# A two-layer encoder with routed experts: turning and splitting the next expert's rows ahead of the last FFN block's transposes

### What is the reference?

```python
D_MODEL, SEQ, D_FF, N_EXPERTS, TOP_K = 1024, 256, 2816, 8, 2

def swiglu(h, w_gate, w_up, w_down):
    return (jax.nn.silu(h @ w_gate) * (h @ w_up)) @ w_down

def moe_swiglu(h, w_router, b_router, w_gate, w_up, w_down):
    logits = jnp.einsum('bsd,de->bse', h, w_router, preferred_element_type=jnp.float32) + b_router.astype(jnp.float32)
    top_val, top_idx = lax.top_k(logits, TOP_K)
    top_w = jax.nn.softmax(top_val, axis=-1)
    gates = jnp.einsum('bsk,bske->bse', top_w, jax.nn.one_hot(top_idx, N_EXPERTS, dtype=jnp.float32)).astype(h.dtype)
    y = jnp.zeros_like(h)
    for e in range(N_EXPERTS):
        y = y + gates[..., e:e + 1] * swiglu(h, w_gate[e], w_up[e], w_down[e])
    return y
```

### Which lines change?

On all three engines the gather of the next expert's rows is named before, and no longer after, the transposes of the last FFN block and the split of their result. On TensorE the eight transposes of `gather` stand ahead of the two of `hid_T`. On ScalarE `gather_hi` stands ahead of `ffn_tail` (the copy to hidT_hi), where it stood behind it and behind the first two weight units of the next expert. On VectorE `gather_lo` stands ahead of `hidT` in the same way. The first expert of a round keeps its gather in `start`. No work is added or left out.

```diff
 # ScalarE
-            def start(e, q, it, before=None):
+            def start(e, q, it, before=None, first=False):
                 u = FFN0[1] + FFN_UNITS * e
                 for k in (0, 1):
                     act_split(act, u + k, it)
-                gather_hi(e, q)
+                if first:
+                    gather_hi(e, q)
                 ffn(NSTEP * (e + 1), u, it, 1, steps=False, before=before)

             def pair(q, last):
                 it = act.snap(q * 11)
                 ffn(NSTEP, FFN0[1], it, 1, start=False)
+                gather_hi(1, q)
                 ffn_tail(NSTEP, it, 1)
                 start(1, q, it, lambda: y_rows(0, q))
                 ffn(2 * NSTEP, FFN0[1] + FFN_UNITS, it, 1, start=False)
+                if not last:
+                    gather_hi(0, act.snap(q + 1))
                 ffn_tail(2 * NSTEP, it, 1)
...
 # VectorE
-            def start(e, q, it):
+            def start(e, q, it, first=False):
                 u = FFN0[1] + FFN_UNITS * e
                 for k in (0, 1):
                     dve_split(dve, u + k, it)
-                gather_lo(e, q)
+                if first:
+                    gather_lo(e, q)
                 ffn(NSTEP * (e + 1), u, it, 1, steps=False)

             def pair(q, last):
                 it = dve.snap(q * 11)
                 ffn(NSTEP, FFN0[1], it, 1, start=False)
+                gather_lo(1, q)
                 hidT(NSTEP, NSTEP - 1, 0, it, 1)
                 start(1, q, it)
                 ffn(2 * NSTEP, FFN0[1] + FFN_UNITS, it, 1, start=False)
+                if not last:
+                    q1 = dve.snap(q + 1)
+                    gather_lo(0, q1)
                 hidT(2 * NSTEP, NSTEP - 1, 0, it, 1)
...
 # TensorE
                 steps(0, q, it)
+                gather(1, q)
                 hid_T(NSTEP, NSTEP - 1, 0, it, 1)
-                gather(1, q)
                 last_down(0, it)
                 expert_start(1, q, it)
                 steps(1, q, it)
-                hid_T(2 * NSTEP, NSTEP - 1, 0, it, 1)
                 if not last:
                     q1 = pe.snap(q + 1)
                     gather(0, q1)
+                hid_T(2 * NSTEP, NSTEP - 1, 0, it, 1)
                 last_down(1, it)
                 if not last:
                     expert_start(0, q1, pe.snap(it + 11))
```

More of the change, by code:

```diff
@@ L946, in _ @@
                 q0 = act.snap(r * (NE // 2))
-                start(0, q0, act.snap(q0 * 11))
+                start(0, q0, act.snap(q0 * 11), first=True)
                 with act.Fori(0, NE // 2 - 1) as pr:
@@ L1480, in pair @@
                 ffn(2 * NSTEP, FFN0[1] + FFN_UNITS, it, 1, start=False)
+                if not last:
+                    q1 = dve.snap(q + 1)
+                    gather_lo(0, q1)
                 hidT(2 * NSTEP, NSTEP - 1, 0, it, 1)
                 if not last:
-                    start(0, dve.snap(q + 1), dve.snap(it + 11))
+                    start(0, q1, dve.snap(it + 11))
             with dve.Fori(0, nr) as r:
                 q0 = dve.snap(r * (NE // 2))
-                start(0, q0, dve.snap(q0 * 11))
+                start(0, q0, dve.snap(q0 * 11), first=True)
                 with dve.Fori(0, NE // 2 - 1) as pr:
```

### What does the profiler show before the change?

One profiled execution on the slowest core, in us unless ns is written; L12 is line 12 of the kernel. 1 busy time (PEld: TensorE's weight loads), 2 busy tenths in 40 slices (PEclk: granted clock), 3 DMA queues, 4 the chain that ended last, 5 costly groups with the idle time before them and its releaser, 6 DMA issues. The chain is left out here.

```text
span 1970.4 us, 26004 instructions
## 1 busy us (share of the span) xinstructions
PE 1844.3 (94%) x8358; PEld 1451.7 (74%) x8358; DVE 1359.7 (69%) x1693; ACT 1101.2 (56%) x1628; POOL 175.0 (9%) x211
## 2 busy tenths in 40 slices
PE   9899999888999989999989889999999999999993
PEld 6687777676888768787777657777777777777772
DVE  5554576655555575466655558888888888889894
ACT  4445354444444445445435357777777777777772
POOL 2160003001000106100200010000000000000001
PEclk9999999999999999999999989999999999999997
DMA  9547534335555454844333269999999999999992
GB/s 324 167 129 288 171 107 150 106 119 170 172 188 182 156 181 138 312 138 141 128 128 129 78 232 360 366 363 363 360 366 363 362 361 365 364 364 362 353 363 105
DMA packets 309782, 471.61 MB, mean 239 GB/s; under 512 B 15664, under 2 KB 226480, under 8 KB 309712
## 3 DMA queue, kind: packets, MB, share of 16 engines
q1 hardware_dynamic: 296560, 422.84, 63.2%
q0 software_dynamic: 13008, 47.78, 7.0%
q10 hardware_dynamic: 144, 0.07, 0.0%
HBM read 442.31 MB, written 28.31 MB: 239 GB/s over the span
## 5 line engine op out<-in xcount | busy, mean ns | idle before, releaser
L281 DVE TENSOR_TENSOR w_lo<-raw,w_hi 128x1024 fp32r<-128x1024 f32 (+2 forms) x806 | 954.7, 1225 | 255.6 <-ACT w_hi L276 247.6
L276 ACT ACTIVATE w_hi<-raw 128x1024 fp32r<-128x1024 f32 (+2 forms) x806 | 805.8, 1047 | 269.1 <-PE ps L1519 264.1
L1517 PE MATMUL ps<-w_hi,oT_hi 128*128 128x512 f32 (+1 forms) x968 | 394.5, 408 | 24.4 <-DVE oT_lo L1464 9.8
L1519 PE MATMUL ps<-w_hi,oT_lo 128*128 128x512 f32 (+1 forms) x968 | 379.8, 392 | 0.0
L1518 PE MATMUL ps<-w_lo,oT_hi 128*128 128x512 f32 (+1 forms) x968 | 378.6, 391 | 0.0
L1517 PE MATMUL ps<-w_hi,hT_hi 128*128 128x512 f32 (+1 forms) x752 | 300.8, 400 | 24.2 <-DVE hT_lo L993 5.6
L1519 PE MATMUL ps<-w_hi,hT_lo 128*128 128x512 f32 (+1 forms) x752 | 294.7, 392 | 0.0
L1518 PE MATMUL ps<-w_lo,hT_hi 128*128 128x512 f32 (+1 forms) x752 | 294.6, 392 | 0.0
L1517 PEld LDWEIGHTS ps<-w_hi,oT_hi 128*128 128x128 f32 x968 | 183.0, 189 | 78.6 <-issue 16.4
L1519 PEld LDWEIGHTS ps<-w_hi,oT_lo 128*128 128x128 f32 x968 | 182.8, 189 | 40.1
L1518 PEld LDWEIGHTS ps<-w_lo,oT_hi 128*128 128x128 f32 x968 | 183.8, 190 | 32.1
(11 more groups left out here) (207 smaller groups left out, 1546.4 us busy)
## 6 DMA issues: line engine op xcount, KB each, us to landing
raw<-in_moe_w_gate_dram SPq DMA_DIRECT2D x176, 512.0 KB, 5.1
raw<-in_moe_w_up_dram SPq DMA_DIRECT2D x176, 512.0 KB, 6.9
raw<-in_moe_w_down_dram SPq DMA_DIRECT2D x176, 512.0 KB, 5.2
raw<-in_w_in_dram SPq DMA_DIRECT2D x72, 512.0 KB, 4.7
raw<-in_mem_wkv_dram SPq DMA_DIRECT2D x32, 512.0 KB, 5.2
raw<-in_w_branch_dram SPq DMA_DIRECT2D x24, 512.0 KB, 4.6
raw<-in_w_in_dram SPq DMA_DIRECT2D x24, 480.0 KB, 5.9
raw<-in_dense_w_gate_dram SPq DMA_DIRECT2D x22, 512.0 KB, 4.0
```

Of the source, the lines that this page charges most:

```text
L276: nc.scalar.activation(w_hi[:, hi_slot(us), 0:w], raw_of(us), ACT.Copy).then_inc(s_hi, 1)
L281: nc.vector.tensor_tensor(w_lo[:, hi_slot(us), 0:w], raw_of(us), w_hi[:, hi_slot(us), 0:w].bitcast(f32), ALU.subtract).then_inc(s_lo, 1)
L1517: T.matmul(out, a_hi, b_hi, start=start, stop=False)
L1519: return T.matmul(out, a_lo, b_hi, start=False, stop=stop)
```

### How long did it take before?

| | |
|---|---|
| median of 3 runs | 1974.92 us (1973.2 to 1975.29) |
| the profiled execution's own time | 1972.03 us |
| its span in the profile | 1970.4 us |
| busy TensorE, VectorE, ScalarE over the span | 94%, 69%, 56% |
| first and last rows' split oT_lo in the experts | 1151.7 us, 1842.6 us |

### What happened to the run time?

The kernel now needs 0.87% more time.

| | before | changed |
|---|---|---|
| median | 1975.11 us (1973.2 to 1977.35, 4 runs) | 1992.25 us (1987.94 to 1997.06, 4 runs) |
| ratio | | 1.0087, 95% interval 1.0061 to 1.0113 |
| span of the profiled execution | 1970.4 us | 1986.3 us |

What follows compares the result with a forecast made beforehand. TensorE was taken as the bound where the change acts. Each handover's last down projection starts 2.55 us later and 1.1 us comes back: net +1.4 us, times seven +10 us, giving 1985 us, range 1981 to 1989.

Steps and rivals of the forecast that it cites:

- The chain: At each handover, the rows' copy (1.02 us) and remainder (1.22) precede the hidden rows' split; last down projection starts 2.55 us later.
- What comes back: Behind the last down projection, the next expert starts at once, so the 1.1 us gap before its first matmul is regained.
- the net: Per handover, the later projection start less the time regained behind it: +1.4 us, times seven, +10 us.
- The weight splits behind the handover: They start later too, but lose under half a microsecond relative to TensorE's new start, which four slots should absorb.
- the down projection then takes what it took: Once started, an expert's last down projection on TensorE lasts as long as before the change.
- The way it could have ended faster: ScalarE and VectorE finish the rows during the block before; only 1.1 us is removed seven times: 1967 us; faster, chance 0.02.

### Why was the prediction right in direction and short in size?

The prediction was slower, 1985 us with 1981 to 1989 as the range; 1992.25 us was measured. It forecast +10 us, and +17 came out. A handover is here the time from the start of the last matmul ahead of the transposes, which ends the down projection of an expert's second-to-last block, to the start of the next expert's first matmul; there are seven. "The experts" are the time from the first copy of rows (oT_hi) to the last copy of hidden rows (hidT_hi).

**The chain was right.** The prediction said that the copy and the remainder of the next expert's rows would stand ahead of the two operations that release the last down projection, and start that projection 2.55 us later. (The terms it names end at 1842.36, which is 2.44 us later; it rounded up.) Measured were 2.40 us: 4.05 instead of 1.65 us after the last matmul ahead of the transposes. TensorE's wait there went from 0.17 to 2.56 us.

**What comes back was sized well, the net a little high.** The prediction gave back the 1.1 us between the projection's end and the new expert's first matmul; at full clock 1.1 to 1.3 us came back. The net was put at +1.4 us a handover, +10 us in all. With the wait filled by matmuls of zeros, where every handover ran at full clock, the seven took 48.3 us against 39.8 before: 1.22 us each, 8.5 in all.

**The weight splits behind the handover** were to be absorbed by the four slots. Nothing in the traces speaks against it: at full clock the experts grew by 6.5 to 8.8 us (793.8 and 795.0 against 786.2 and 787.3), about what the handovers alone grew by.

**The step that failed: "the down projection then takes what it took".** The sum put the time that TensorE spends at half clock (a granted 1.2 instead of 2.4 GHz) at no change. But behind 6 of the 14 waits in two traces of the changed kernel TensorE ran for 3.4 us at half clock. From the projection's start to the new expert's first matmul it then took 4.0 to 4.4 us instead of 2.85, and the handover 8.0 to 8.5 us instead of 6.9. With the wait filled by matmuls of zeros, and nothing else altered, 0 of 14 handovers had such a stretch, and the experts took 793.8 and 795.0 us instead of 797.2 and 800.0: 4.2 us less on average, in a kernel with more work. Neither the kernel before (14 handovers, waits up to 1.1 us) nor one with only TensorE's order changed (7 handovers with a wait of 1.0 us on either side of the projection) has such a stretch.

**What these two parts don't account for.** 8.5 and 4.2 us make 12.7, about 1988 us, which is still inside the range. The other 4.4 us lie outside the experts. Of the 15.9 us between the first two profiles, 5.7 lie ahead of the experts, where the code is unchanged, 11.0 in them and -0.8 behind them. The time ahead of them differs with the half clock too: 40.4 and 50.0 us of it in two traces of the kernel before, whose experts began at 1150.6 and 1155.4 us; 57.3 and 60.6 us in two of the changed kernel, whose experts began at 1156.3 and 1160.9. Whether that is chance or comes with the change stays open. For the change speaks that all six traces of altered kernels (53.8 to 60.7 us, beginning at 1156.0 to 1160.9) lie above both of the kernel before. Against it speaks that in a later comparison the changed kernel took 11.9 us more by the medians, 1.0062 times the time before, and the experts' own growth is as much (798.6 against 786.75 us, means of two traces each). And the kernel with the hidden rows' split put first, whose experts began at 1156.0 us, was 8.1 us faster than before by the medians, more than its experts gained. The changed kernel's four runs of the first comparison spent 105 us at half clock on average, by their spans and granted clocks, and its four of the later one 96, which goes with the smaller difference. Either way the range of 4 us to each side was narrow beside a kernel whose 14 runs on one chip lie between 1970.87 and 1982.2 us.

**The way it could have ended faster** was that ScalarE and VectorE finish the rows while TensorE is in the block before. The program order rules it out: the transposes come after that block, and ScalarE stood idle 1.56 us until they were done.

**The main cause, then:** the change puts the next expert's rows ahead of the hidden rows that this expert's last down projection waits for, on all three engines, to save a wait of 1.0 us behind that projection. With TensorE's order alone changed, the eight transposes no longer cover the copy and remainder of the hidden rows (0.4 us each): the projection starts 0.84 us later, nothing comes back, and a handover takes 0.87 us longer. ScalarE's and VectorE's order puts 2.25 us of work on the rows (copy 1.02, remainder 1.23) into the same chain: another 1.56 us ahead of the projection, 1.2 of them given back behind it. Together that loses 1.22 us at each of seven handovers, 8.5 us; the idle stretch that it opens on TensorE costs about 4 us more through the clock. With the rows' split ahead of the next expert's weight splits but behind the hidden rows' split, and TensorE in its order of before, the wait ahead of the projection is 0.19 us, a handover takes 4.99 us, and the kernel takes 1970.44 us, 0.9962 times the time before (interval 0.9946 to 0.9979).

### What carries over to other kernels?

Where engines work in order and a projection covers a long chain for what comes next, put first what releases the covering work, and the long chain right behind it: with the 0.4 us split and its transposes first and the 2.25 us split second a handover took 4.99 us, the other way round 6.9. Work that covers a short chain on the other engines, as the eight transposes did, does so only if it stands behind the start of that chain: moved ahead of it, it cost 0.87 us a handover. When a sum opens a new wait on TensorE, look in the new trace at the granted clock behind it as well, since the wait may cost more than its length. A range should be no narrower than the kernel's own scatter, which one profile and three runs don't show.

### What did the runs show of the hardware?

An idle wait of 2.56 us on TensorE, amid otherwise dense matmuls, was followed by 3.4 us at half clock in 6 of 14 cases, and in none of 14 when matmuls of zeros filled 2.32 us of it. The changed kernel, right behind its first and its second handover:

```profile
1259.10:1262.60 3.50, 3.50 (x10) 2.70 (x10) 2.00 (x3) 1.26 (x2) 0.00 (x0) 0.54 0.73 222
1360.10:1363.60 3.50, 3.50 (x17) 2.87 (x16) 2.83 (x3) 2.05 (x3) 0.00 (x0) 1.00 0.74 214
```

The same code after the same wait, 10 matmuls at a granted clock of 0.54 against 17 at 1.00, and TensorE reads as busy all through in both; the busy time doesn't tell them apart, the count and the clock do. Which handovers are hit changes from one execution to the next, two in one trace and four in another. The Trainium skill, "TensorE: Matmul & The Clock Gate", section "What's actually happening", says that the gate's default is the half rate, released by activity, and that its watching runs free of the kernel, so that one kernel measures different numbers of slow matmuls from run to run. The traces agree in this, that the same wait is hit in some executions and not in others; what decides it for a given wait, no run here shows.
